# Linear attention: where the low-rank decay products and the softplus stand between the key and query groups

### What is the reference?

```python
def _gla_decay(a, w2, b):
    z = (a @ w2 + b).astype(jnp.float32)
    return _heads(jax.nn.log_sigmoid(z) / C_GATE_TAU, C_HEADS)
...
    qc_ = _heads(qC, C_HEADS) * C_DK ** -0.5
    kc_, vc_ = _heads(kC, C_HEADS), _heads(vC, C_HEADS)
    af, ab = jnp.split(aC, 2, axis=-1)
    la_f = _gla_decay(af, p['wa2_f'], p['ba_f'])
    la_b = _gla_decay(ab, p['wa2_b'], p['ba_b'])
    o_f, _ = _gla_scan(qc_, kc_, vc_, la_f, s_f)
    o_b, _ = _gla_scan(_flip(qc_), _flip(kc_), _flip(vc_), _flip(la_b), s_b)
```

### Which lines change?

On TensorE the second key group moves behind the four decay products; on ScalarE the copy of the second key group moves behind Abs, Exp and Ln. Nothing else is touched. The instructions are the same in kind and number.

```diff
@@ TensorE
-                    for hh in range(2):
-                        features_major(uk, hh, P * hh, P, hT, NT * P).then_inc(S["group_done"], 1)
+                    features_major(uk, 0, 0, P, hT, NT * P).then_inc(S["group_done"], 1)
                     for d in range(2):
...
                         for hh in range(2):
                             nc.tensor.matmul(bank[4 + 2 * d + hh][:, :], g["w2"][:, d, P * hh:P * (hh + 1)],
                                              a_rows[:, :], start=True, stop=True).then_inc(S["gla_z"], 1)
+                    features_major(uk, 1, P, P, hT, NT * P).then_inc(S["group_done"], 1)
                     for hh in range(2):
                         features_major(uq, hh, P * hh, P, hT, nq_tok).then_inc(S["group_done"], 1)
@@ ScalarE
-                    for hh in range(2):
+                    def key_rows(hh):
                         b = wait_group(uk, hh)
                         nc.scalar.copy(g["k"][:, :, hh, :], b[:, :].rearrange("p (t i) -> p t i", t=NT))\
                             .then_inc(S["evac_act"], 1)
+
+                    key_rows(0)
 
                     for j in range(4):
...
                     for j in range(4):
                         nc.scalar.activation(g["t1"][j], g["t1"][j], ACT.Ln, bias=1.0).then_inc(S["gla_soft"], 1)
+                    key_rows(1)
                     for hh in range(2):
                         b = wait_group(uq, hh)
```

### What does the profiler show before the change?

One profiled execution on the slowest core, in us unless ns is written; L12 is line 12 of the kernel. 1 busy time (PEld: TensorE's weight loads), 2 busy tenths in 40 slices (PEclk: granted clock), 3 DMA queues, 4 the chain that ended last, 5 costly groups with the idle time before them and its releaser, 6 DMA issues. The chain is left out here.

```text
span 3792.0 us, 28408 instructions
## 1 busy us (share of the span) xinstructions
PE 3106.0 (82%) x9458; PEld 1516.4 (40%) x9458; DVE 1951.6 (51%) x4414; ACT 802.5 (21%) x2174; POOL 903.9 (24%) x826
## 2 busy tenths in 40 slices
PE   6989898999898777777777777798989986777776
PEld 3444545444443222222323222444547772232222
DVE  1464534011247676676766765354442156676754
ACT  2344332100211111111111111233332021111111
POOL 0010000000014444444444444110000004444442
PEclk8989998999999999999999999999999998999999
DMA  5112523222229999999999999612533419999998
GB/s 197 35 37 92 181 88 111 79 84 70 70 88 420 422 419 421 409 409 422 412 421 408 421 412 421 245 55 75 200 108 106 144 67 414 422 419 421 414 421 335
DMA packets 226888, 985.57 MB, mean 260 GB/s; under 512 B 18883, under 2 KB 71029, under 8 KB 128437
## 3 DMA queue, kind: packets, MB, share of 16 engines
q0 software_dynamic: 113792, 815.86, 52.3%
q1 hardware_dynamic: 110928, 167.26, 13.1%
q10 hardware_dynamic: 2020, 0.62, 0.1%
HBM read 982.64 MB, written 1.05 MB: 259 GB/s over the span
## 5 line engine op out<-in xcount | busy, mean ns | idle before, releaser
L1030 PE MATMUL banks<-ring,arena 128*128 128x512 f32 x1840 | 867.3, 616 | 286.9 <-ACT arena L1407 286.9
L1030 PE MATMUL banks<-arena 128*128 128x512 f32 x1232 | 582.5, 617 | 221.5 <-ACT arena L1407 221.5
L1923 DVE SCALAR_TENSOR_TENSOR arena<-ring,arena 128x1024 f32<-128x1024 f32 x460 | 559.4, 1225 | 361.8 <-DMA ring<-in_peer_uv,arena 358.6
L552 POOL DMA_INDIRECT arena<-in_peer_uv,arena x308 | 348.9, 1133 | 1449.0 <-POOLq L591 1014.3
L552 POOL DMA_INDIRECT ring<-in_peer_uv,arena x460 | 521.6, 1134 | 615.5 <-PE banks L1030 597.2
L1030 PEld LDWEIGHTS banks<-ring,arena 128*128 128x128 f32 x1840 | 339.4, 193 | 813.5 <-ACT arena L1407 463.3
L1407 ACT ACTIVATE arena<-ident,arena 128x128 f32<-128x128 f32 x768 | 266.2, 393 | 1588.6 <-DVE arena L1930 1588.6
L674 PE MATMUL banks<-hT,ring 128*128 128x512 f32 (+1 forms) x1536 | 529.5, 499 | 2.8 <-ACTq L1417 2.8
L1923 DVE SCALAR_TENSOR_TENSOR arena<-arena 128x1024 f32<-128x1024 f32 x308 | 375.5, 1225 | 276.6 <-DMA arena<-in_peer_uv,arena 275.2
L1030 PEld LDWEIGHTS banks<-arena 128*128 128x128 f32 x1232 | 227.8, 194 | 572.1 <-ACT arena L1407 308.4
L674 PEld LDWEIGHTS banks<-hT,ring 128*128 128x128 f32 x1536 | 291.8, 192 | 220.6 <-issue 198.8
(11 more groups left out here) (233 smaller groups left out, 2599.2 us busy)
## 6 DMA issues: line engine op xcount, KB each, us to landing
ring<-in_w_mod SPq DMA_DIRECT2D x24, 2048.0 KB, 9.7
ring<-in_w_in SPq DMA_DIRECT2D x34, 1024.0 KB, 5.5
ring<-in_w_in SPq DMA_DIRECT2D x16, 2048.0 KB, 8.1
ring<-in_w_pq SPq DMA_DIRECT2D x8, 2048.0 KB, 8.0
ring<-in_w_oc SPq DMA_DIRECT2D x8, 1024.0 KB, 7.9
ring<-in_w_out SPq DMA_DIRECT2D x4, 2048.0 KB, 7.7
ring<-in_peer_uv,arena POOLq DMA_INDIRECT x460, 13.6
arena<-in_peer_uv,arena POOLq DMA_INDIRECT x308, 13.7
```

What stands on the lines that cost most here:

```text
L552: pool.indirect_dma_start(out=slots[k % R], out_offset=None, in_=table, in_offset=bass.IndirectOffsetOnAxis(ap=e["idx"][:, i, k % PK:k % P ...
L1030: last = nc.tensor.matmul(bank[i % 2 + 2 * c][:, :], e["diag"][:, g % DB, :], slots[k % R][:, D + 512 * c:D + 512 * (c + 1)], start=(k % P ...
L1923: v.scalar_tensor_tensor(out=e["junk"][:, g % 2, :], in0=slots[(g - first) % R][:, 0:D], scalar=1.0, in1=e["tok"][:, i, :], op0=ALU.mult, ...
```

### What were the times without the change?

| | before |
|---|---|
| median of 3 runs | 3792.51 us |
| lowest, highest | 3786.78, 3794.13 us |
| profiled execution, its own time | 3793.84 us |
| its span | 3792.0 us |
| TensorE busy | 3106.0 us, 82% |
| VectorE busy | 1951.6 us, 51% |
| ScalarE busy | 802.5 us, 21% |
| granted TensorE clock, mean | 0.963 |
| decay products (line 822) | 32 matmuls, 592 ns each |

### Did it help?

About level: a run takes 0.15% more time than it did.

| | before | after |
|---|---|---|
| median, 20 runs each | 3790.62 us | 3797.29 us |
| lowest, highest | 3784.60, 3795.77 us | 3791.91, 3800.76 us |
| ratio | | 1.0015, 95% interval [1.0008, 1.0021] |
| profiled execution, its own time | 3793.84 us | 3792.31 us |
| its span | 3792.0 us | 3790.5 us |

The kernel became slower by 0.15%, 5.7 us by the ratio. The two profiled executions happen to lie the other way round (1.5 us), inside the scatter of single runs. So the spans say nothing here, and the traces are read stage by stage.

A forecast was written before the change was run, and what follows sets the result against it. The prediction took TensorE to set the end where the change acts, with zero gain and about 3.5 us of stalls on the decay products' weight: 3792.5 + 3.5 = 3796 us, range 3789 to 3801.

The forecast's parts named there:

- The permutation of matmuls gains nothing, because TensorE is never idle there: Linear attention block heads: TensorE's matmuls are only permuted, none removed or added, so value groups begin at the same time; gain zero.
- The earlier softplus frees nobody: Products and softplus move forward about 6.9 us, VectorE's differences and scans finish earlier, but nobody on the critical path waited; gain zero.
- The later copy of the second key group costs nothing: ScalarE's copy of the second key group comes later at no cost, since its first reader comes after the scans.
- The load lands 6.5 to 8.6 us after its issue and TensorE stalls: Before the decay products: their weight lands a median 7.6 us after issue, and TensorE, asking 6.9 us earlier, stalls for it.
- The sum of the stalls: 0.5, 1.3, 1 and 0.7 us, 3.5 in all: TensorE's predicted stalls for the decay products' weight in blocks one to four, together about 3.5 us.
- Nothing gives it back later: After the decay products: nothing later recovers the stalls, so the whole 3.5 us is added to the kernel's time.

### Why the prediction held, and where its sum was off

The change moves the second key group of linear attention behind the four decay products. The kernel took 3797.29 us against 3790.62, ratio 1.0015 [1.0008, 1.0021]. The main cause is that TensorE now asks for the products' weight `w2` one key group (6.9 us) earlier, before its load has landed. In each of the four linear attention blocks the products start about 0.1 us after the landing, which is 0.95, 1.82, 0.25 and 2.20 us later than the end of the first key group would allow. With the changed order kept and `w2` loaded first, on a semaphore of its own, the waits vanish and the kernel takes 3789.40 us, ratio 0.9995 [0.9986, 1.0004]. With the old order and `w2` loaded first it takes 3791.03 us, 1.0001 [0.9992, 1.0010], so the load's place alone is worth nothing measurable.

- *The permutation of matmuls gains nothing, because TensorE is never idle there.* Shown. With the load out of the way, the heads of the four blocks (first VectorE instruction to first value product) sum to 115.41 us in the new order and 115.39 in the old. That they agree this closely is in part luck: with the old order and `w2` first they summed to 116.20, with single heads 2.21 us longer and 1.40 us shorter, as the granted clock of the first key group differed.
- *The earlier softplus frees nobody.* Held. With the load out of the way the new order is not measurably faster (0.9995, interval including 1).
- *The later copy of the second key group costs nothing.* Held, by the same run. Putting ScalarE's copy back in front of the softplus, with TensorE's new order kept, did not help: 3799.57 us, 1.0024 [1.0015, 1.0033], an interval that overlaps that of the change. In the fourth block of that run the key transpose then waited 1.37 us for VectorE.
- *The load lands 6.5 to 8.6 us after its issue and TensorE stalls.* Shown: it landed 6.9 to 8.7 us after its issue in the changed kernel, median 7.4. With both key groups behind the products the waits grew to 34.7 us in all and the kernel took 3831.1 us.
- *The sum of the stalls: 0.5, 1.3, 1 and 0.7 us, 3.5 in all.* Too small, and the term of the fourth block most of all. The heads grew by 1.02, 1.92, 0.32 and 2.34 us, 5.6 in all. The trace before already had each load's own landing: 7.5, 6.5, 7.6 and 8.6 us after issue. With the issue 6.9, 5.2, 7.0 and 6.9 us ahead of the key group's end as its copy shows it, that gives 0.6, 1.3, 0.6 and 1.7 us, 4.2 in all; the 0.7 of the fourth block goes with the median landing of 7.6 and not with its own. The rest, 1.4 us, is small terms that the sum did not have: the products took 3.67 to 3.70 us instead of 3.60, the landings differed by up to 0.5 us from those before, and some 0.2 us in each block is lost that no wait's row shows (0.78 shown against 0.95 lost in the first, 1.66 against 1.82 in the second, nothing against 0.25 in the third). With no wait, the first product starts 0.16 us before the key group's last matmul has ended (318.79 against 311.82 + 7.13); behind a wait this overlap is gone.
- *Nothing gives it back later.* In agreement: the heads' sum is 5.6 us, the measured ratio means 5.7, with an interval of 3.0 to 8.0 us. That the two meet so closely is luck, as the heads are those of one execution. What a block loses depends on the clock that its first key group meets. In the fourth block the wait's row shows only 0.47 us of the 2.20, because the group itself, at a granted clock of 0.70, ended late. Before, it took 8.4 us, partly at the lower clock level; at full clock, as with the old order and `w2` first, it takes 7.0, and the same landing would then cost about 3.6 us instead of 2.2 (an estimate from these rows). In the run with ScalarE's old order, a slow first key group in the second block (granted clock 0.79) left no wait at all.

The predicted 3796 us stood on a median of 3792.5 us from three runs; the 20 runs put it at 3790.6. So the predicted step was +3.5 us, and the measured one +5.7 by the ratio, +6.7 by the medians. The forecast of 3796 us lies closer to the measured 3797.29 than its step does to the measured step, because it began 1.9 us too high.

### What carries over to other kernels?

Before an operation moves forward in a list, look up when each of its operands lands, not only which engine waits for its result: a load that was out of sight with 4.8 to 6.3 us to spare held the products up by 0.3 to 2.2 us after a move of 6.9. Take the landing of each instance and not the median. The operands needed first should be loaded first and have a semaphore of their own. The two were changed together here, but with `w2` first the last of the four loads still landed 6.7 to 8.6 us after its issue, and a counter shared by all four would have waited for that one. Where the engine with the move is busy throughout and nobody waits for the result, there is nothing to win, only such a wait to find.

### What did the runs show of the hardware?

- The position in the queue set the landing more than the size did. The 256 KB of `w2` landed a median of 7.6 us after issue as the last of four loads (7.4 in the changed kernel), while the 516 KB of the first tile landed after 4.3. Loaded first, `w2` landed after 4.8, and a tile of 448 KB, now last, after 7.6 where it had taken 5.6 as the third. The load of `w2` when it is first:

```profile
L581 POOL DMA_DIRECT2D arena<-in_wa x4: 536/558/577, 310.2 to 2746.7; - x4
...
DMA to landing us min/median/max: 3.6/4.8/6.7
```

  The Trainium skill says in "DMA: Bandwidth & Descriptors", section "Queues, rings and completion order", that each DMA engine takes turns between the queue rows it has work for. The trace agrees in the fourth block of the changed kernel. A weight load of 2048 KB for the ring was issued at 2744.98 and landed 11.9 us later, at 2756.9. The first three small loads of the block were issued after it, from 2747.04 on, and landed before it, at 2753.6 to 2755.6. No run here took the ring's transfer away, so its share in the landing times stays open.
- A wait of 8 to 10 us on a load cost TensorE more than its length: in the first block the granted clock was 0.50 (1.2 GHz of 2.4) when the eight products started, and they took 6.41 us instead of 3.60 (5.15 to 6.22 in the other blocks). After the waits of 0.8 and 1.7 us in the changed kernel they took 3.67 and 3.70. The Trainium skill, in "TensorE: Matmul & The Clock Gate", section "HAM oscillation — how this bites in real kernels", describes the same: a wait for a DMA lets the clock drop, and the next tile starts slow.
